# A decoder layer with three mixers and sparse experts: diagonal matrices in the first products, later value products, smaller steps in the RWKV chain and in the last projection

## What was changed

1. Start: the rows are no longer scaled before they are turned. The norm factors are put on the diagonal of a matrix, and the turning product uses that in place of the identity. The meta tokens are loaded ahead of the constants; the table of the root is loaded before the tokens are there.
2. Attention: the value products of a step come one step later, behind the next scores and z projection and ahead of the next transposes.
3. DeltaNet: one more r/k/v projection stands before the chain (7 instead of 6), one fewer behind it.
4. RWKV chain: `tokens(c + 1)` no longer waits for the state update (its value part is put in another PSUM bank), and the wait for the kept tokens stands behind the products with the state.
5. Output projection: each half of a `w_out` piece is loaded once its own place is free; the wait for router weights and norm stands at `p` 2. SyncE waits on one more semaphore before the second half of each expert part; in the output projection it is released one piece later than the first half.

```diff
         @block.tensor
         def _(pe):
-            pe.wait_ge(ld, 48)
-            pe.wait_ge(xn_ready, 2)
-            pe.wait_ge(xn_act, 1)
+            pe.wait_ge(xn_ready, 1)
...
-                pe.transpose(b[:, 0:META], XM[0:META, 128 * k:128 * (k + 1)], ident[0:META, 0:META])
+                pe.matmul(b[:, 0:META], XM[0:META, 128 * k:128 * (k + 1)], NDM[0:META, 0:META], start=True, stop=True)
                 for a in range(2):
-                    mm = pe.transpose(b[:, META + 128 * a:META + 128 * (a + 1)], XT[:, a, 128 * k:128 * (k + 1)], ident)
+                    mm = pe.matmul(b[:, META + 128 * a:META + 128 * (a + 1)], XT[:, a, 128 * k:128 * (k + 1)], ND[:, a, :], start=True, stop=True)
...
         @block.scalar
+            act.activation(stats[:, 393:394], stats[:, 392:393], ACT.Sqrt)
             act.wait_ge(ldx[0], 16)
...
-            act.wait_ge(ld, 48)
+            act.wait_ge(ldm, 16)
...
-            act.wait_ge(rc0, 1)
-            act.activation(XT[:, 1, :], XT[:, 1, :], ACT.Copy, scale=stats[:, 5:6]).then_inc(xn_act, 1)
...
         @block.vector
-            v.drain().then_inc(rc0, 1)
-            v.tensor_scalar(XT[:, 0, :], XT[:, 0, :], stats[:, 4:5], None, ALU.mult).then_inc(xn_ready, 1)
-            v.tensor_scalar(XM[0:META], XM[0:META], stats[0:META, 6:7], None, ALU.mult).then_inc(xn_ready, 1)
+            v.drain()
+            v.wait_ge(ld, 32)
+            for a in range(2):
+                v.tensor_scalar(ND[:, a, :], ident, stats[:, 4 + a:5 + a], None, ALU.mult)
+            v.tensor_scalar(NDM[0:META, 0:META], ident[0:META, 0:META], stats[0:META, 6:7], None, ALU.mult)
+            v.drain().then_inc(xn_ready, 1)
...
-            for i in range(17):
+            for i in range(18):
...
-                if i >= 1:
-                    i_ = i - 1
+                if i >= 2:
+                    i_ = i - 2
                     h, a = i_ // 2, i_ % 2
-                    pe.wait_ge(a_pn, i_ + 1)
-                    if i_ >= 1:
-                        pe.wait_ge(a_pc, i_)
-                    for t in range(a + 1):
-                        pe.transpose(psum[6][:, 128 * t:128 * (t + 1)], PX[:, i_ % 2, META + 128 * t:META + 128 * (t + 1)], ident)
-                    pe.transpose(psum[6][0:META, 256:384], PX[:, i_ % 2, 0:META], ident).then_inc(a_pt, 1)
                     pe.wait_ge(a_pc, i_ + 1)
...
+                if 1 <= i < 17:
+                    i_ = i - 1
+                    h, a = i_ // 2, i_ % 2
+                    pe.wait_ge(a_pn, i_ + 1)
+                    if i_ >= 1:
+                        pe.wait_ge(a_pc, i_)
+                    for t in range(a + 1):
+                        pe.transpose(psum[6][:, 128 * t:128 * (t + 1)], PX[:, i_ % 2, META + 128 * t:META + 128 * (t + 1)], ident)
+                    pe.transpose(psum[6][0:META, 256:384], PX[:, i_ % 2, 0:META], ident).then_inc(a_pt, 1)
...
-        RKV_EARLY, RKV_PREP = 2, 6
+        RKV_EARLY, RKV_PREP = 2, 7
...
                 if c:
                     pe.wait_ge(r_tk, c)
-                    pe.wait_ge(r_st, c)
...
-                        b, at = (psum[4], 128 * q + 64 * j) if j < 2 else (psum[5], 64 * q)
+                        b, at = (psum[4], 128 * q + 64 * j) if j < 2 else (psum[3], 64 * q)
...
-                pe.wait_ge(r_tk, c + 1)
                 if c:
                     pe.wait_ge(r_st, c)
                 for h in range(RH):
...
+                pe.wait_ge(r_tk, c + 1)
                 for h in range(RH):
...
-            pe.wait_ge(f_ld, 80)
             for p in range(8):
                 if p in (2, 4):
                     pe.sem_inc(e_used, 1)
+                if p in (3, 5):
+                    pe.sem_inc(e_half, 1)
...
+                if p == 2:
+                    pe.wait_ge(f_ld, 80)
...
-        def out_load(act, p):
-
-            n = N_OUT + 2 * p
+        def out_load(act, p, half):
+
             if p < 2:
-                act.wait_ge(pdone, max(uses_with(N_LAST + 18 + 2 * p), uses_with(N_LAST + 19 + 2 * p)))
-            for a in range(2):
-                at, landed, _ = raw_place(n + a)
...
+                act.wait_ge(pdone, uses_with(N_LAST + 18 + 2 * p + half))
+            elif half == 0:
+                act.wait_ge(o_half, p - 1)
+            else:
+                act.wait_ge(pdone, M_OUT + 2 * (p - 1))
+            at, landed, _ = raw_place(N_OUT + 2 * p + half)
...
             for p in range(8):
-                if p < 7:
-                    out_upper(act, p + 1, 0)
-                    out_upper(act, p + 1, 1)
+                for z in range(2):
+                    if p < 7:
+                        out_upper(act, p + 1, z)
+                    if p < 6:
+                        out_load(act, p + 2, z)
                 act.wait_ge(h2s, 2 * p + 2)
-                if p < 6:
-                    out_load(act, p + 2)
...
         def sp_moe(sp):
...
                                 for a, w in enumerate((e_gate, e_up)):
+                                    if a:
+                                        sp.wait_ge(e_half, (r * (NE // 4) + i) * 12 + (c + 1))
...
         def pe_moe(pe):
             pe.drain()
             pe.sem_inc(e_used, 2)
+            pe.sem_inc(e_half, 2)
...
                             mm.then_inc(e_used, 1)
+                            pe.sem_inc(e_half, 1)
```

More of the change, by code:

```diff
@@ L307, in program @@
         ldx = [sem(f"tokens_loaded{a}") for a in range(2)]
+        ldm = sem("meta_tokens_loaded")
         sq1, rc0 = sem("second_half_squared"), sem("token_reciprocals")
@@ L335, in program @@
         XJ, XJ2 = view(W0 + 3 * D, D), view(W0 + 4 * D, D)
+        ND, NDM = view(W0 + 5 * D, 2, 128), view(W0 + 5 * D + 256, 128)
         b_t, b_b, b_c, b_g, b_p = sem("ba_turned"), sem("ba_copied"), sem("ba_functions"), sem("log_decays"), sem("log_decay_sums")
@@ L1083, in merge_evac @@
             evac(act, m + 1, BB[:, u % 2, :], cols=SEQ)
-        def out_load(act, p):
-            n = N_OUT + 2 * p
+        def out_load(act, p, half):
             if p < 2:
-                act.wait_ge(pdone, max(uses_with(N_LAST + 18 + 2 * p), uses_with(N_LAST + 19 + 2 * p)))
-            for a in range(2):
-                at, landed, _ = raw_place(n + a)
-                act.dma_start(view(at, 8, 256), w_out.rearrange("(k p) n -> p k n", p=128)[:, 8 * a:8 * a + 8, 256 * p:256 * (p + 1)]
-                              ).then_inc(landed, 16)
+                act.wait_ge(pdone, uses_with(N_LAST + 18 + 2 * p + half))
[4 more added lines that the diff above has]
+            at, landed, _ = raw_place(N_OUT + 2 * p + half)
+            act.dma_start(view(at, 8, 256), w_out.rearrange("(k p) n -> p k n", p=128)[:, 8 * half:8 * half + 8, 256 * p:256 * (p + 1)]
+                          ).then_inc(landed, 16)
         def out_upper(act, p, half):
@@ L1152, in keep @@
                 act.activation(BK[:, c % 2], psum[4][:, :].rearrange("p (q a n) -> p q a n", q=4, a=2), ACT.Copy)
-                act.activation(VV[:, c % 2], psum[5][:, 0:256].rearrange("p (q n) -> p q n", q=4), ACT.Copy)
+                act.activation(VV[:, c % 2], psum[3][:, 0:256].rearrange("p (q n) -> p q n", q=4), ACT.Copy)
                 act.drain().then_inc(r_tk, 1)
@@ L1190, in act_rest @@
                 if u == 46:
-                    out_load(act, 0)
-                    out_load(act, 1)
+                    for p in range(2):
+                        for z in range(2):
+                            out_load(act, p, z)
                     out_upper(act, 0, 0)
@@ L1456, in program @@
         eld = [sem(f"expert_weights_loaded{i}") for i in range(4)]
-        e_used = sem("expert_slots_free")
+        e_used, e_half = sem("expert_slots_free"), sem("expert_slots_free_for_second_halves")
         f_sq, f_rt, f_hn, f_ld = sem("ffn_squares"), sem("ffn_roots"), sem("ffn_normed"), sem("router_loaded")
@@ L1814, in _ @@
                 sp.dma_start(XT[:, a], x[128 * a:128 * (a + 1)]).then_inc(ldx[a], 16)
+            sp.dma_start(XM[0:META], meta).then_inc(ldm, 16)
             sp.dma_start(CONST, con).then_inc(ld, 16)
             sp.dma_start(PARAM, par).then_inc(ld, 16)
-            sp.dma_start(XM[0:META], meta).then_inc(ld, 16)
             win = w_in.rearrange("(k p) n -> p k n", p=128)
@@ L2001, in _ @@
             act.wait_ge(sq1, 1)
-            act.activation(stats[:, 4:7], stats[:, 0:3], ACT.Sqrt, scale=1.0 / D, bias=con_("eps")).then_inc(rt0, 1)
-            act.wait_ge(rc0, 1)
-            act.activation(XT[:, 1, :], XT[:, 1, :], ACT.Copy, scale=stats[:, 5:6]).then_inc(xn_act, 1)
+            act.activation(stats[:, 4:7], stats[:, 0:3], ACT.Sqrt, scale=1.0 / D, bias=stats[:, 394:395]).then_inc(rt0, 1)
+            act.wait_ge(ld, 32)
             for k in range(KT):
@@ L2044, in _ @@
                         evac(act, M_Z + i // 2, ZR[:, i // 2, :], cols=SEQ)
-                if i >= 1:
+                if i >= 2:
+                    i_ = i - 2
+                    h, a = i_ // 2, i_ % 2
```

(9 more changed lines are left out.)

## The program it belongs to

```python
h = rmsnorm(concat([meta, x]), norm_mix)          # (272, 2048)
proj = h @ w_in                                   # split: DeltaNet, MLA, RWKV r/k/v + lora, three gates
# y_a: gated DeltaNet, 8 heads, in chunks
# y_b: MLA, 8 heads, blocks of 128 queries
s = (q_nope @ k_nope.T + q_rope @ k_rope.T) * scale        # causal mask
o = softmax(s) @ v
# y_c: RWKV-7, 16 heads of 64, a recurrence over tokens
S = S * w_t + (S @ a_t) b_t.T + v_t k_t.T
y = S @ r_t
merged = sum(sigmoid(gate[i]) * (y[i] @ w_branch[i]) for i in range(3))
x = x + merged @ w_out
# experts: 1 group of 4, then 2 of its 8 experts for each token; 32 experts
x = x + moe(rmsnorm(x, norm_ffn))     # silu(xb @ w_gate[e]) * (xb @ w_up[e]) @ w_down[e]
out = rmsnorm(x, norm_final)[16:]
```

## The kernel as it stood

| what | value |
|---|---|
| time, median of 3 | 2533.39 us |
| profiled execution, time and span | 2531.07 us, span 2529.2 us |
| TensorE busy | 2065.5 us (82%) |
| DMA | 592.82 MB, mean 234 GB/s |
| first product on TensorE | 19.88 us into the span |
| on the chain before it: meta tokens landed at 13.30, square 1.91, table load 1.28, root 0.30, scaling of tokens 1.29, of meta tokens 1.20 | us |
| output projection: one piece `p` of 96 products | 11.38 us unhindered, 13.42 and 13.68 in two pieces |
| loads of `w_out` on the chain there (two halves, 2 MB) | 14.34 and 15.12 us |
| TensorE busy, clock: 60 to 250 us; 250 to 500 us; 1000 to 1250 us | 189.57, 1.00; 227.49, 0.88; 216.33, 0.95 |

### One profiled run, no edit

The page is one execution under the profiler, slowest core; times in us unless marked ns, Lnnn a source line. Parts: engine busy times, 40 slices in busy tenths (PEclk is TensorE's granted clock), DMA queues, the critical chain, the costliest instruction groups (busy, mean ns, idle before and its releaser), DMA issues.

```text
span 2529.2 us, 43330 instructions
## 1 busy us (share of the span) xinstructions
PE 2065.5 (82%) x18678; PEld 1491.8 (59%) x18678; DVE 872.0 (34%) x1342; ACT 428.7 (17%) x838; POOL 153.6 (6%) x143
## 2 busy tenths in 40 slices
PE   6999998899799999988889888776666666666665
PEld 4999856667676888777789887322322222222222
DVE  5565651157236437300164334222222222222222
ACT  2100111150112110011134333110101010111101
POOL 0000000000000010100035410000000000000000
PEclk9999988799997999989999998888888888788887
DMA  5555432124322345513357374999999999999996
GB/s 158 147 167 168 125 114 61 56 84 126 94 76 85 109 139 152 147 53 90 93 159 221 129 266 166 420 422 422 422 422 422 422 422 422 422 422 422 422 422 283
DMA packets 355452, 592.82 MB, mean 234 GB/s; under 512 B 16944, under 2 KB 302000, under 8 KB 304864
## 3 DMA queue, kind: packets, MB, share of 16 engines
q1 hardware_dynamic: 332432, 566.16, 60.3%
q10 hardware_dynamic: 21616, 21.29, 2.5%
q0 software_dynamic: 1280, 3.54, 0.6%
HBM read 587.10 MB, written 3.87 MB: 234 GB/s over the span
## 4 chain that ended last, share of the span: by engine, by line
PE 52%; DMA 33%; DVE 6%; DVEq 3%; issue 2%; ACT 2%; SPq 1%; ACTq 1%; POOL 0%; POOLq 0%
PE bank L1868 25%; DMA arena<-in_e_up 19%; DMA arena<-in_e_down 10%; PE bank L1893 9%; PE bank L1566 3%; PE bank L998 3%; PE bank L1589 2%; DVE arena L586 1%; DMA arena<-in_w_out 1%; PE bank L886 1%; DVE arena L583 1%; DVEq L584 1%; SPq L1490 1%; DVEq L631 1%; DVE arena L580 1%
## 5 line engine op out<-in xcount | busy, mean ns | idle before, releaser
L1868 PE MATMUL bank<-arena 128*128 128x256 f32 (+3 forms) x2944 | 694.7, 397 | 0.1
L1868 PEld LDWEIGHTS bank<-arena 128*128 128x128 f32 (+2 forms) x2944 | 564.7, 194 | 125.2 <-issue 28.1
L1566 PE MATMUL bank<-arena 128*32 128x256 f32 x4096 | 307.5, 466 | 166.4 <-DMA arena<-in_e_up 166.4
L1566 PEld LDWEIGHTS bank<-arena 128*32 128x32 f32 x4096 | 159.9, 133 | 336.0 <-DMA arena<-in_e_up 153.5
L1766 DVE TENSOR_TENSOR arena<-arena,bank 128x512 f32<-128x512 f32 x264 | 169.5, 684 | 517.0 <-PE bank L1543 504.0
L1589 PE MATMUL bank<-arena 128*32 128x512 f32 x1024 | 168.0, 815 | 106.0 <-DMA arena<-in_e_down 105.6
L1989 ACT ACTIVATE arena<-bank 128x256 f32<-128x256 f32 (+5 forms) x211 | 81.7, 388 | 922.7 <-PE bank L1868 664.8
L1893 PE MATMUL bank<-tokens_upper,weights_upper 128*128 128x272 f32 (+3 forms) x624 | 181.5, 291 | 5.5 <-DVEq L2097 5.1
L1893 PE MATMUL bank<-tokens_lower,weights_upper 128*128 128x272 f32 (+3 forms) x624 | 181.0, 290 | 0.0
L1893 PE MATMUL bank<-tokens_upper,weights_lower 128*128 128x272 f32 (+3 forms) x624 | 180.7, 290 | 0.0
L1589 PEld LDWEIGHTS bank<-arena 128*32 128x32 f32 x1024 | 44.2, 142 | 206.3 <-issue 174.8
(11 more groups left out here) (350 smaller groups left out, 1709.1 us busy)
## 6 DMA issues: line engine op xcount, KB each, us to landing
arena<-in_e_gate SPq DMA_DIRECT2D x64, 2048.0 KB, 29.2
arena<-in_e_up SPq DMA_DIRECT2D x64, 2048.0 KB, 32.9
arena<-in_e_down SPq DMA_DIRECT2D x64, 2048.0 KB, 31.0
arena<-in_w_in SPq DMA_DIRECT2D x116, 1024.0 KB, 5.2
arena<-in_w_branch SPq DMA_DIRECT2D x24, 1024.0 KB, 5.3
arena<-in_w_out ACTq DMA_DIRECT2D x16, 1024.0 KB, 7.7
arena<-in_w_q_up SPq DMA_DIRECT2D x8, 576.0 KB, 3.9
arena<-in_w_kv_up SPq DMA_DIRECT2D x4, 1024.0 KB, 4.9
```

Source lines behind the costliest of these rows:

```text
L1566: mm = pe.matmul(psum[2][32 * q:32 * q + 32, 0:256], XGT[:, b, jj, 32 * m:32 * m + 32], w[:, :, k, 128 * q:128 * q + 128], start=h == 0 an ...
L1868: mm = pe.matmul(psum[m % 2][0:rows, 0:cols], lhs, rhs, start=first, stop=last)
```

## Measured

New time over old: 0.9714, so faster.

The changed kernel takes 2459.7 us (median of 4 runs, 2451.25 to 2464.12) against 2531.5 us before (median of 4 runs, one more than the table above has): ratio 0.9714, 95% interval 0.9683 to 0.9745, some 72 us less. The forecast was 2477 us, 2458 to 2503.

A forecast was written before the change was run, and what follows sets the result against it. Full DMA engines bound the expert stage; before it TensorE's waits count, each delaying that stage by its own length. Seven waits and the start sum to 56 us, with little given back: 2477 us, range 2458 to 2503.

The forecast's parts named there:

- The expert stage sets nothing but its start: Expert stage: DMA engines full at 422 GB/s, bytes the same, so it keeps its length and only starts sooner.
- Attention, forecast 13 us: Attention: the wait for copied probabilities (9.8) gets a step to hide in, value products fill half the softmax wait (9.0).
- RWKV chain, forecast 19 us: RWKV chain: token products during the state update remove 14.5 us, state products cover copies (7.9); 19 of 22.4 us go.
- DeltaNet, forecast 5 us: DeltaNet: one more projection in the 9.7 us wait for the stored inverse gains 5 us, with less work behind the chain.
- Output projection, forecast 14 us: Output projection: the norm wait (7.8) goes but first weights limit, 5 us; two waits of 6.3 for halved weights shrink, 9 us.
- Start, forecast 5 us gained: Kernel start: without scalings and table load, and with meta tokens sooner, the first product comes about 5 us earlier.
- The way to the other side: Missing expert weights and transfer gaps (19 us) plus a lower clock (40 us) give back all, ending near 2537 us.

## Review

### Why the time fell more than forecast

The main cause of the 72 us is that TensorE no longer stops for short moments, and that its clock then stays at the full level for longer. From attention to the end of the output projection it idled 46 us less, and the same products kept it busy for 37 us less; of these 83 us the start of the kernel gave back 5 and the expert stage and tail 7. The attention stage alone gives 35 us: 14 us of waits and 21 us of clock. With only the order of attention put back the kernel took 2502.65 us; with that old order and worthless transposes in the waits it took 2480.12 us, and the clock of the stage went from 0.79 to 0.97 with no useful work moved.

The forecast said that waits removed ahead of the expert stage would shorten the kernel by their length, 56 us in all, to 2477 us. The kernel took 2459.7 us, 1.7 us above the lower end of the range. That it lies inside the range is in part luck: terms that were 33 us too small (attention, output projection, DeltaNet) stood against terms that were 17.5 us too large (start, RWKV chain, later stages).

Point by point:

- **The expert stage sets nothing but its start.** It was forecast that this stage, where the DMA engines are full, keeps its length and only starts sooner, so that each removed wait ahead of it counts in full. Right in kind: it started 78.5 us sooner and the span ended 71.7 us sooner. Its length was 947.6 us against 941.8. Six kernels that request the two halves of an expert part apart gave 942.1 to 954.1 us, and one that requests them together again, and is else the changed kernel, 950.5 us. So the 5.8 us are not shown to be the split requests', and what spreads this stage by 1% stays open.
- **Attention, forecast 13 us, measured 34.8.** This is the term that was mis-sized most. The waits fell by 14.2 us, near the 13 (the two parts of it, 9.8 and half of 9.0, make 14.3). What was left out is that work at half clock between the waits becomes faster as well: 21 us. The forecast had the right rows, 0.88 where TensorE had gaps and 1.00 where it had none, and drew from them only that denser work would cost nothing; it put no price on the clock coming back. A single wait there was 0.6 to 1.3 us long. Four further kernels with the new order of attention took 102.0 to 102.5 us for the stage, so the 105.0 us measured here are rather a long case. The Trainium skill, "TensorE: Matmul & The Clock Gate", section "A second HAM failure mode: psum-queue depth-cycling", tells of a kernel in which frequent short idles between groups of products make the clock swing between its two levels. The trace agrees with that section: 58 us of this 140 us stage were at half clock, in eight pieces, and 16 us of 105, in three pieces, after the change.
- **RWKV chain, forecast 19 us, measured 18 with the stage ahead of it.** The size was right, the make-up was not, and that is luck: of the 22.4 us of the two waits only 8.3 went (14.5 to 8.5 and 7.9 to 5.6). Over the whole chain TensorE idled 11.1 us less (31.5 to 20.3), and the same products kept it busy for 4.8 us less (176.4 to 171.7), at a mean clock of 0.97 instead of 0.93. With both waits put back the kernel took 2475.35 us and the chain 204.8 us, 12.8 of the 15.9 us; with only the old order of attention put back the chain took 196.2 us, so some of its gain hangs on the stages ahead of it. The new 8.5 us of idle time fall in the middle of a series of token products (in one chunk after 66 of its 96 instructions, for 2.07 us), where the program has no wait and the profile no releaser, so what causes them stays open.
- **DeltaNet, forecast 5 us, measured 6.1.** The number is near, but not for the forecast's reason alone. One more projection in the wait for the stored inverse cut it from 9.7 to 6.1 us, and the stage as a whole idled 3.0 us less. The other 3.1 us are products that ran faster: the time at half clock fell from 23.9 to 14.4 us. With only the old order of attention put back, the stage had its 23.9 us at half clock again and took 261.1 us instead of 258.4, though its own new order and its short wait (5.7 us) were kept. So 2.7 of the 6.1 us came with the attention ahead.
- **Output projection, forecast 14 us, measured 24.4** (6.0 ahead of its first product, 18.4 in it). The waits for the norm (7.8) and for split weights (12.5) went nearly completely, where a remainder of 6 was kept back, and the clock rose from 0.93 to 1.00: the same products kept TensorE busy for 97.8 instead of 103.7 us. Two edits served one end: with the late requests for `w_out` put back the stage took 101.2 us instead of 97.8, with the expert parts requested whole 98.3, and the kernel's time was that of the changed kernel in both (2460.97 and 2462.44 us). Either was enough here.
- **Start, forecast 5 us gained, measured 5.2 us lost.** The first product did come 6.4 us sooner (13.51 against 19.88 us). The step that failed is the silent one, that turning by a diagonal matrix costs what a transpose costs. It takes two instructions where a transpose takes one: 1.69 us for each of the 16 rounds against 0.83, so 27 us of turning against 13. With scaled tokens and transposes, but the early loads kept, the first product came at 15.08 us, so the diagonal matrix had saved 1.6 us for 13.7 us of longer turning; the first split product started at 33.59 us instead of 43.56, and the kernel took 2443.34 us, some 6 to 10 us less than this explains; what gave the rest stays open. The Trainium skill, "TensorE: Matmul & The Clock Gate", "Terms", calls the transpose mode 4 times faster for FP32; here the ratio of a round is 2.0, and the measurement decides.
- **The way to the other side** that the forecast named was that a lower clock under denser work and missing expert weights give all back. Neither came: the clock rose in every stage that lost waits, and the DMA share in the expert stage was 1.00.

The sum: 56 us forecast, 71.7 measured in the traces. 21.8 us too little in attention, 10.4 in the output projection, 1 in DeltaNet; 10 too much at the start, 1 in RWKV, and 6.4 for the later stages, for which nothing had been set.

### What to carry to other kernels

Where TensorE sets the pace of a stretch and its granted clock there is under 1.00, price a short wait that comes back every few microseconds at more than its own length: up to (1 - clock) times the stretch may come on top. It is an upper bound: 29.4 us in attention, of which 21 came back, and 14.6 us in the RWKV chain, of which the busy time shows 4.8. In the expert stage, where the DMA engines are full, the clock of 0.83 costs nothing that these runs show. Where the wait can't be removed, work thrown away in it can still pay: it gained 22 us over the same order without it. And count passes before a float32 multiplication is folded into a transpose: a product by a diagonal matrix took twice the TensorE time of the transpose (27 against 13 us), and brought the first product only 1.6 us forward.

### What was not expected of the hardware

- Idle gaps of 0.6 to 1.3 us, 18.8 us or 13% of a stage, went with 58 us at half clock. Removing 14 us of them made the work between them 21 us shorter.
- Filling with transposes of a constant counted: 160 of them raised the clock of the stage from 0.79 to 0.97. The Trainium skill, "TensorE: Matmul & The Clock Gate", "Part 4: PE-mode transpose", says that transposes do not count as busy in the way that other products do. This run does not bear that out for transposes between ordinary products.
- At the start, 27 us of back-to-back products with diagonal matrices seem not to have brought the clock up. Their rounds took 1.69 us from first to last, 0.29 us for each instruction of 128 columns, where the added transposes of the filled attention stage took some 0.12 us each at a clock of 0.97. The split products, after 3.0 us without a product, first came every 0.23 us and then, from 47 us on, every 0.13 us. In the timeline of the changed kernel (start, length):

```profile
45.80 0.43 PE L1907 MATMUL bank<-tokens_upper,weights_lower 128*16 128x272 f32 x1
46.03 0.43 PE L1907 MATMUL bank<-tokens_lower,weights_upper 128*16 128x272 f32 x1
...
48.10 0.29 PE L1907 MATMUL bank<-tokens_upper,weights_upper 128*16 128x272 f32 x1
48.22 0.29 PE L1907 MATMUL bank<-tokens_upper,weights_lower 128*16 128x272 f32 x1
```

The column of the granted clock shows 1.00 there, because the trace has no clock record ahead of 47 us; the pace of the products is the better witness, and that the clock was at half ahead of 47 us is inferred from it.
- A 1 MB half of `w_out` landed 15.4 us after its request with 4 MB of expert weights requested in the same microsecond. The first half of a pair landed after 14.3 and 15.1 us with 4 MB requested 0.5 to 2 us ahead of it, and after 7.4 to 8.9 us with 2 MB requested 2 to 3 us ahead.
